# Grouping the linear-attention matmuls of a decoder-step kernel by contraction size

**Profiler page.** One profiled execution on the slowest core, in us unless ns is written; L12 is line 12 of the kernel. 1 busy time (PEld: TensorE's weight loads), 2 busy tenths in 40 slices (PEclk: granted clock), 3 DMA queues, 4 the chain that ended last, 5 costly groups with the idle time before them and its releaser, 6 DMA issues.

```text
span 1515.2 us, 22501 instructions
## 1 busy us (share of the span) xinstructions
PE 1468.8 (97%) x9502; PEld 1430.2 (94%) x9502; DVE 610.0 (40%) x702; ACT 450.7 (30%) x607; POOL 389.8 (26%) x292
## 2 busy tenths in 40 slices
PE   5799999998999999999999999999999999999997
PEld 4799999997799999989999999999999999999997
DVE  3639999996352365552322201112001211022124
ACT  5531153337352343332232301122002211023111
POOL 4754222122502221101212222222222222222220
PEclk9999999999899999999999999999999999999998
DMA  8422151011142341185111111111111111111113
GB/s 294 133 70 63 42 57 43 29 43 43 59 168 97 124 142 43 43 293 195 42 42 56 42 56 42 42 52 45 54 43 42 42 55 42 56 42 42 50 34 112
DMA packets 47293, 114.06 MB, mean 75 GB/s; under 512 B 7656, under 2 KB 23288, under 8 KB 45824
## 3 DMA queue, kind: packets, MB, share of 16 engines
q1 hardware_dynamic: 46480, 108.41, 23.1%
q10 hardware_dynamic: 752, 4.75, 0.8%
HBM read 100.85 MB, written 12.30 MB: 75 GB/s over the span
## 4 chain that ended last, share of the span: by engine, by line
PE 89%; DVE 6%; POOL 2%; ACT 2%; issue 1%; DMA 0%; ACTq 0%; SPq 0%; DVEq 0%
PE ps L1116 58%; PE ps L1217 11%; PE ps L1473 5%; POOL w_split L590 2%; DVE ps L1736 2%; PE ps L1507 2%; PE m L1187 2%; PE ps L1426 1%; PE m L1386 1%; PE ps L1301 1%; PE ps L1303 1%; PE ps L1230 1%; PE ps L1486 1%; PE ps L1605 1%; PE ps L1351 1%
## 5 line engine op out<-in xcount | busy, mean ns | idle before, releaser
L590 POOL TENSOR_TENSOR w_split<-w_raw,w_split 128x512 fp32r<-128x512 f32 x234 | 329.4, 1429 | 1063.4 <-ACT w_split L653 1063.3
L1116 PE MATMUL ps<-a_op,w_split 128*128 128x344 f32 x3240 | 510.1, 319 | 0.0
L1116 PEld LDWEIGHTS ps<-a_op,w_split 128*128 128x128 f32 x3240 | 509.0, 188 | 0.2
L1116 PE MATMUL ps<-b_op,w_split 128*128 128x344 f32 x2304 | 362.6, 319 | 0.0
L1116 PEld LDWEIGHTS ps<-b_op,w_split 128*128 128x128 f32 x2304 | 361.7, 188 | 0.2
L1217 PE MATMUL ps<-a_op,w_split 128*128 128x344 f32 x1440 | 232.9, 321 | 0.0
L1217 PEld LDWEIGHTS ps<-a_op,w_split 128*128 128x128 f32 x1440 | 226.6, 188 | 1.9 <-issue 1.4
L653 ACT ACTIVATE w_split<-w_raw 128x1024 fp32r<-128x1024 f32 x117 | 122.8, 1050 | 249.8 <-PE ps L1116 243.6
L1736 DVE SCALAR_TENSOR_TENSOR ps<-conv_in,par,ps 128x1024 f32<-128x1024 f32 x116 | 149.7, 1290 | 3.6
L2111 DVE SCALAR_TENSOR_TENSOR tmp<-ps,rstd 128x1032 f32<-128x1032 f32 x32 | 39.5, 1233 | 215.1 <-PE ps L1116 203.2
L2121 DVE TENSOR_TENSOR x_res<-x_res,ps 128x1032 f32 x24 | 29.5, 1229 | 230.8 <-PE ps L1116 230.8
(11 more groups left out here) (223 smaller groups left out, 1076.7 us busy)
## 6 DMA issues: line engine op xcount, KB each, us to landing
w_raw<-in_wt SPq DMA_DIRECT2D x117, 512.0 KB, 3.6
cache_b<-in_cache_v SPq DMA_DIRECT2D x8, 1024.0 KB, 12.7
x_in<-in_x ACTq DMA_DIRECT2D x4, 1032.0 KB, 10.2
x_spill<-x_res SPq DMA_DIRECT2D x8, 516.0 KB, 2.6
w_more<-in_wt SPq DMA_DIRECT2D x8, 512.0 KB, 4.1
cache_a<-in_cache_k SPq DMA_DIRECT2D x2, 2048.0 KB, 11.6
cache_b<-in_cache_k SPq DMA_DIRECT2D x2, 2048.0 KB, 10.6
x_res<-in_x SPq DMA_DIRECT2D x1, 3096.0 KB, 13.0
```

The lines of the kernel that those rows point to most:

```text
L590: gp.tensor_tensor(w_split[:, slot, 1, part, :], src, w_split[:, slot, 0, part, :].bitcast(F32), ALU.subtract).then_inc(w_low_done, 1)
L1116: last = pe.matmul(ps[:, b, 0:w], w_split[:, slot, wp, k, :], src[:, k, xp, c0:c0 + w], start=(k == 0 and j == 0), stop=(k == KT - 1 and j ...
```

**Old kernel.**

| what | value |
|---|---|
| PE busy | 1468.8 us, 97% of the span |
| DVE / ACT / POOL busy | 610.0 / 450.7 / 389.8 us |
| mean granted TensorE clock | 0.990 of full |
| scores' products in `outputs` (L1301) | 64 records, 380.9 to 408.9 us |
| states' products in `outputs` (L1303) | 56 records, 383.2 to 409.2 us |
| sample output (L1338) | 32 records, 6.4 us |
| sums of squares (L1351) | 24 records, 9.0 us |
| low parts of the convolution (POOL L606) | 4 instructions, 9.4 us |

**Task.**

```python
# S_t = diag(a_t) S_{t-1} + k_t v_t^T,  o_t = q_t S_t   (chunks with a scan between them)
scores = einsum('bnihd,bnjhd,bnijhd->bnhij', q, k, decay)      # inside a chunk
o_intra = einsum('bnhij,bnjhv->bnihv', scores, v)
chunk_kv = einsum('bnjhd,bnjhv->bnhdv', k_in, v)
def step(S, xs):
    qc, dec, kv = xs
    o = einsum('bihd,bhdv->bihv', qc, S)                       # what earlier chunks add
    return exp(dec)[..., None] * S + kv, o
o = o_intra + o_inter
o = rms_norm(o, gla_g) * silu(r)                               # gated
out = concat([conv_out, o]) @ w_out
```

**Change tried.**

1. `outputs(r)` runs all eight products with the scores first and then all products with the states (four in round 0, eight in the others), instead of one of each in turn. Each bank is opened by its first product and closed by its last. The wait for the states stands between the two groups.
2. `sample_out` swaps its operands. The weights are now 32-column strips of `q_strip` (zeros around two columns of q) and the state moves with 128 columns; four samples go to four 32-row strips of one bank. DVE copies the 128 x 128 result to `o_strip`, PE transposes it (`smp_turn`), and two DVE copies pick the sample columns out of it. `gate_prompt(0)` stands between the two, `gate_prompt(1)` after.
3. DVE no longer fills `small[:, 80:112]` (one memset, two copies) ahead of the scores; POOL zeroes `q_strip` after the layer-norm scale, and DVE puts q into it (two copies) between `state_after(0)` and `state_after(1)`.
4. ACT does all four `key_read` before the four `silu`.
5. POOL makes the sample states before the low parts of the convolution's operands.

```diff
+        q_strip = rstd[:, 0:2 * NS * 38].rearrange("p (a s w) -> p a s w", a=2, s=NS)
+        o_strip = walpha_mask
 # POOL
-            for m in range(CT):
-                gp.wait_ge(operand_high, 16 + m + 1)
-                gp.tensor_tensor(a_op[:, m, 1, :], conv_y[:, m, :], a_op[:, m, 0, :].bitcast(F32), ALU.subtract).then_inc(conv_low, 1)
-
+            gp.wait_ge(conv_normed, CT)
+            gp.memset(q_strip[:, :, :, :], 0.0).then_inc(q_strip_zeroed, 1)
             gp.wait_ge(decays_ready, 1)
...
+            for m in range(CT):
+                gp.wait_ge(operand_high, 16 + m + 1)
+                gp.tensor_tensor(a_op[:, m, 1, :], conv_y[:, m, :], a_op[:, m, 0, :].bitcast(F32), ALU.subtract).then_inc(conv_low, 1)
 # ACT
-            key_read(0)
-            key_read(1)
-            silu(0)
-            key_read(2)
-            silu(1)
-            key_read(3)
-            silu(2)
-            silu(3)
+            for g in range(4):
+                key_read(g)
+            for m in range(CT):
+                silu(m)
 # PE
-                if r >= 1:
-                    pe.wait_ge(state_ready, 4 * (2 * r + 1))
...
+                parts = [(j, 2 * r + j // 2, j % 2, par_) for j in range(4) for par_ in range(2)]
+                for j, c, pair, par_ in parts:
+                    h = 2 * pair + par_
+                    last = pe.matmul(go_bank[r % 2][par_][:, j * C:(j + 1) * C], v_tok[:, c, h * DV:(h + 1) * DV],
+                                     sc_t[:, pair, c, par_, :], start=(j == 0), stop=False)
+                pe.wait_ge(state_ready, 4 * (2 * r + 1))
+                for j, c, pair, par_ in parts:
+                    if c >= 1:
+                        p0 = DK * par_
+                        last = pe.matmul(go_bank[r % 2][par_][:, j * C:(j + 1) * C], state[p0:p0 + DK, c - 1, pair, :],
+                                         q_t[p0:p0 + DK, pair, NS + C * c:NS + C * (c + 1)], start=False, stop=(j == 3))
...
-                    for s in range(NS):
-                        j = pair * NS + s
-                        last = pe.matmul(bank[:, 2 * j:2 * j + 2], st_smp[:, pair, s * DV:(s + 1) * DV],
-                                         small[:, 80 + 2 * j:82 + 2 * j], start=True, stop=True)
+                    for g in range(2):
+                        for j in range(4):
+                            s, w0 = 4 * g + j, 6 - 2 * (2 * pair + g)
+                            last = pe.matmul(bank[32 * j:32 * j + 32, 0:DV], q_strip[:, pair, s, w0:w0 + 32],
+                                             st_smp[:, pair, s * DV:(s + 1) * DV], start=(pair == 0 and g == 0),
+                                             stop=(pair == 1 and g == 1))
+            pe.wait_ge(q_strip_ready, 1)
             fill(("smp", 0), sample_out)
+            pe.wait_ge(strip_read, 1)
+            fill(("smp_turn", 0), lambda bank: pe.transpose(bank[:, 0:P], o_strip[:, :], ident[:, :]))
 # DVE, ahead of the scores
-            link(dve.memset(small[:, 80:112], 0.0))
-            for par_ in range(2):
...
-                link(dve.tensor_copy(dst, q_t[rows, :, 0:NS]))
 # DVE, in the stage
-            for c in range(4):
+            state_after(0)
+            dve.wait_ge(q_strip_zeroed, 1)
+            for par_ in range(2):
+                rows = slice(DK * par_, DK * (par_ + 1))
+                link(dve.tensor_copy(q_strip[rows, :, :, 6 + par_], q_t[rows, :, 0:NS]))
+            dve.engine_nop().then_inc(q_strip_ready, 1)
+            for c in range(1, 4):
                 state_after(c)
...
-            gate_prompt(0)
-            gate_prompt(1)
             wait_full(dve, ("smp", 0))
-            dve.tensor_copy(small[:, 160:192], bank[:, 0:32]).then_inc(sample_out_read, 1)
+            dve.tensor_copy(o_strip[:, :], bank[:, 0:DV]).then_inc(strip_read, 1)
+            gate_prompt(0)
+            wait_full(dve, ("smp_turn", 0))
+            for pair in range(2):
+                src = bank[:, 0:P].rearrange("p (j x a g b) -> p a g j x b", j=4, a=2, g=2, b=2, x=4)[:, pair, :, :, 0, :]
+                dst = small[:, 160 + 16 * pair:176 + 16 * pair].rearrange("p (g j b) -> p g j b", g=2, j=4)
+                link(dve.tensor_copy(dst, src))
+            dve.engine_nop().then_inc(sample_out_read, 1)
+            gate_prompt(1)
             gate_prompt(2)
```

More of the change, by code:

```diff
@@ L89 @@
     [name for p in range(T_OUT) for b in range(NB) for name in SLOTS.get((p, b), ()) if name[0] != "v"]
-    + [("kt", g) for g in range(4)] + [("smp", 0)])}
+    + [("kt", g) for g in range(4)] + [("smp", 0), ("smp_turn", 0)])}
 SLOTS.setdefault((PLACE["in", I_R + 2], 1), []).append(("mean",))
@@ L155, in build @@
         walpha = at("walpha", o2, [RANK, 2 * P])
+        walpha_mask = at("o_strip", o2 - 1024, [P, P])
         o2 += 1024
@@ L292, in build @@
         sample_kq_ready = sem("sample_kq_ready")
+        q_strip_zeroed = sem("q_strip_zeroed")
+        q_strip_ready = sem("q_strip_ready")
+        strip_read = sem("strip_read")
         v_spilled = sem("v_spilled")
@@ L1833, in _ @@
             link(dve.tensor_copy(small[:, 64:80].rearrange("p (a s) -> p a s", a=2), k_t[:, :, 0:NS]))
-            link(dve.memset(small[:, 80:112], 0.0))
-            for par_ in range(2):
-                rows = slice(DK * par_, DK * (par_ + 1))
-                dst = small[rows, 80:112].rearrange("p (a s b) -> p a s b", a=2, b=2)[:, :, :, par_]
-                link(dve.tensor_copy(dst, q_t[rows, :, 0:NS]))
             dve.engine_nop().then_inc(sample_kq_ready, 1)
@@ L1899, in gate_prompt @@
                                          in1=r3, op0=ALU.mult, op1=ALU.mult).then_inc(gla_products, 1)
-            gate_prompt(0)
-            gate_prompt(1)
             bank, b, _ = misc(("smp", 0))
             wait_full(dve, ("smp", 0))
-            dve.tensor_copy(small[:, 160:192], bank[:, 0:32]).then_inc(sample_out_read, 1)
+            dve.tensor_copy(o_strip[:, :], bank[:, 0:DV]).then_inc(strip_read, 1)
+            gate_prompt(0)
+            bank, b, _ = misc(("smp_turn", 0))
+            wait_full(dve, ("smp_turn", 0))
[5 more added lines that the diff above has]
+            gate_prompt(1)
             gate_prompt(2)
```

**After the run.** The edit saved 0.84% of the run time.

The changed kernel took 1502.18 us, median of four runs (1498.98 to 1502.81), against 1516.14 for the kernel before on the same chip: a ratio of 0.9916 (95% interval 0.9905 to 0.9928). The forecast was 1503.3, range 1500.4 to 1511.0. A second measurement, on another chip, gave 1505.10 (six runs, 1500.81 to 1510.60) against 1513.78: 0.9954 (0.9936 to 0.9971). The two intervals do not meet, and on the second chip the changed kernel's runs spread by 9.8 us, those of the kernel before by 3.9. So the size has two questions: where the 14 us came from, and why it does not come out alike each time.

What follows compares the result with a forecast made beforehand. From the output projection on PE was taken to bound the kernel, so an earlier T_OUT brings the end forward equally. 0.4 + 11.5 + 4.6 - 2.9 = 13.6 us off 1516.91 gave 1503.3, range 1500.4 to 1511.

Steps and rivals of the forecast that it cites:

- ahead of the scores: Before the scores: a memset and two copies leave DVE, so PE's wait behind them goes; 0.4 us gained.
- start of round 0 (the copies): Two DVE copies return between `state_after(0)` and `state_after(1)`, 0.38 us and a handover; round 0 at 381.3 instead of 380.9.
- rounds: Grouped products in `outputs`: states' products at 0.11 us each, rounds of 3.1 instead of 6.7; 11.5 gained after start delay.
- sample output: 32 records in strips behind the rounds take 1.8 us instead of 6.4; 4.6 gained.
- way back: Sample output to sums: copy, transposition beside `gate_prompt(0)` (2.0), small copies, squares; 3.7 us, 2.9 lost, bounds 2.2 and 3.3.
- sums of squares: From the sums' start to T_OUT: 8.6 us again, partly at half clock, so 0 change.
- the other cases: States' products in the rounds at 0.22 us each (8.7 gained) or 0.42 (3.9 gained), instead of 0.11.
- serial and drained halves: Rivals in the rounds: no overlap of row halves (0.22 each), 1506.1, chance 0.22; 64-row weights cost 0.42, 1510.9, chance 0.12.
- wholly at half clock: Rival: the clock falls at the end of PE's gap and covers all 24 sums records; 1505.0, chance 0.15.
- the clock stayed up through the rounds: Opposite of the rival that the clock stays low through the rounds: slower, 1523, chance 0.04.
- something expected as covered would be late by 13 us: No-change rival: POOL's states or ACT's reads, taken for covered, come 13 us late; chance 0.03.

Runs made afterwards that it cites:

- e7: The kernel before with only the new grouped `outputs`; 1516.76 us in one run.
- e10: e5 with the old sample output (two columns moving, no strips); 1501.15 us in one run.
- e1: Changed kernel with `gate_prompt(0)` moved behind the reading of the turned sample output; 1500.21 us, 0.9911.
- e0: The changed kernel again, unedited, on another chip; 1505.10 us (six runs), 0.9954.
- e3: Changed kernel with ACT's old order, `key_read` and `silu` interleaved as before; 1504.05 us in one run.
- e8: Changed kernel with POOL's first product of the sample states waiting for DVE's two small copies of q; 1503.15 us (six runs), 0.9927.
- e5: Changed kernel with the gate behind the sample output's reading, DVE's q copies before POOL's first product, and ACT's old order; 1498.10 us, 0.9899.
- e2: Changed kernel with POOL's low parts of the convolution waiting until the sample output is read; 1503.76 us in one run.
- e6: Changed kernel with the old, ungrouped `outputs`, products with scores and state in turn; 1515.86 us in one run.
- e11: Changed kernel with `gate_prompt(0)` as a plain product of two tensors, leaving out the norm's factor for head 0; 1500.43 us in one run.

**Why the prediction was right, and where it was not.**

The total was right to 1.1 us, but one term was wrong by 4.1 and others, with 1.9 us that are not the change's, made up for it. That they cancel is luck. The start of T_OUT in the two profiled executions:

| step | forecast | measured |
|---|---|---|
| ahead of the scores | -0.4 | -0.6 |
| start of round 0 (the copies) | +0.4 | -1.1 |
| rounds | -11.9 | -12.5 |
| sample output | -4.6 | -5.3 |
| way back | +2.9 | +7.0 |
| sums of squares | 0 | -0.1 |
| first input tile, ahead of all that changed | | -1.9 |
| sum | -13.6 | -14.4 |

- **Ahead of the scores.** From the first input tile to the layer-norm scale it is 281.2 us in all ten traces without the fill, and 281.8 in the three with it (before, e7, e10). That the first input tile itself started at 84.9 instead of 86.8 is not the change's: it varies by more from execution to execution.
- **The two copies.** Forecast as 0.38 and a handover. Here they took 0.39, but in other executions 2.0 to 3.3, with round 0 up to 3.2 late. That it started sooner here is the clock, which was back at 1.00 from 373, where before it fell after 376 and the chunk sums took 3.75.
- **The rounds.** The price of the states' products held: four of them take 0.65 from their start to the next work's (379.49 to 380.14), eight take 1.09 (383.85 to 384.94), so four more cost 0.44: 0.11 each, as was taken, where 0.22 and 0.42 were the other cases. A round takes 2.97 to 3.07 from its first record to the next work's (forecast 3.1); the wait for ACT was 0.47 (0.3). Round 0 at full clock gave the rest. The Trainium skill (TensorEngine Tiling (Array Packing), Key Properties) has different tiles loading and multiplying in parallel; the traces agree, at half of the 0.22 that a product with all rows costs.
- **The sample output.** 1.08 for 1.8; the strips alone took less than the 1.3, and of the 0.5 added for the change and the way out next to nothing shows behind them (DVE's copy starts 0.07 after their end). The old form's 0.20 a record, which I put on the weights, is that price at half clock. Before, the clock fell just behind the start of these records, and they ran at it from then on:

```profile
409.50:413.00 3.50, 3.50 (x20) 3.48 (x20) 3.17 (x3) 1.75 (x3) 0.00 (x0) 0.60 0.13 52
413.00:416.00 3.00, 2.93 (x14) 2.84 (x14) 0.03 (x2) 0.00 (x0) 0.00 (x0) 0.50 0.00 0
```
- **The way back: the failed step.** I took 2.0 for the gate "beside POOL", bounded by 2.33. The trace of the kernel before has more of that form, and where POOL runs beside it they take 2.3 as well (L1702, in the row below this point: count, then shortest, median and longest in ns). There each waited for the end of one of POOL's, of 1.3 to 2.3 us. But it is no fixed price: 1.28 alone, and 1.83, 1.92, 3.20 and 6.48 beside the same four POOL instructions. e1 shows that without the gate the hole is 1.8, so the gate is what the forecast mis-sized: it left out that DVE can lose to several of POOL's instructions in turn. In the other three traces with this gate ahead of the sums (e0, e3, e8) the hole is 3.2, 4.5 and 3.3, about the 3.7 forecast. The Trainium skill (SBUF — State Buffer, Who interferes with whom) states the mechanism: DVE and GpSimd share ports under a lock that an instruction holds to its end, and an instruction of DVE that reads two operands from SBUF contends with a GpSimd one that reads SBUF. The traces agree, with 6.48 for 1.28; I had not applied it. The copies, with one operand, are held too (2.00 for 0.39). Waiting for one of POOL's subtractions to its end would have made a bound of some 3.6 for the gate (an estimate: 2.35, a quarter of 9.40, and 1.24); that it can lose to the rest of POOL's row, no row of before showed.

```profile
L1702 DVE SCALAR_TENSOR_TENSOR x_in<-x_in,par,rstd x8: 1285/2306/2315, 58.0 to 83.2; 128x1032 f32<-128x1032 f32 x8
```

- **The sums.** The forecast of a gap that brings the clock down held here: it is 1.00 to 398, and 0.50 from 400 to 406, behind a stretch with one transposition. The Trainium skill (TensorE: Matmul & The Clock Gate, PE-mode transpose) says that a transposition does not count as busy for the clock in the same way; no run here tests it, since one of 0.33 us leaves PE idle for the rest of the gap in any case. With a hole of 1.8 behind dense work (e1, e5) the clock stayed at 1.00 and the sums took 6.8, so beside e1 the long gate cost another 1.7. With holes of 2.6 to 3.3 both happened: 6.8 in e0 and e2, 8.4 to 8.5 in e6, e8 and e11. So for a hole as long as the forecast one, 8.6 was one of two outcomes.

The rivals: serial and drained halves fall with the 0.11; the sums were not wholly at half clock (1.00 from 406); and the clock stayed up through the rounds, but for part of round 0 in some executions (1.7 in e3, 0.9 in e0). That something expected as covered would be late by 13 us is nearly what e7 shows when POOL's order is left as it was (12.3): the parts hang together. The grouping frees 13 us that only POOL's new order lets PE use.

Not settled: what makes the changed kernel take 1510.5 in two of its six runs on the second chip. Against its profiled 1500.8, copies of 3.28 (1.2 more), a gate of 6.48 (4.6 more) and the sums wholly at half clock (10.3, an estimate; 3.5 more) would together add some 9 us, which would nearly be enough; no such execution was profiled, so that is argued and not shown. The spreads point to the gate and do not prove it: without it on the path 3.8 and 4.4 us (e1, e5), with it 7.2 (e8) and 9.8, but also 3.8 in the first measurement. The clock is another candidate: in e8 the three runs above 1505 us have a mean granted clock of 0.986 to 0.988, the other three 0.991 or 0.992. In e0 it does not part them (0.989 at 1500.8 and at 1510.6), and whether a low clock is the cause or comes from longer holes is not shown.

**What to carry to other kernels.**

Group small products by what they do to the array's weights, and when that frees time on one engine, look first at which other engine's list was timed to the old end: here neither half gained anything alone. When a vector instruction with two SBUF operands is moved onto the critical path, let its upper bound be the whole of POOL's list that runs beside it, not one row. Put it behind the work that PE waits for; there even 8.9 us of it cost nothing.

**What the runs showed of the hardware.**

- A DVE instruction that reads two operands beside a row of POOL's ended 1.08 to 1.09 us after the end of one of POOL's in all seven traces in which the first gate ran beside them (1.28 alone). In e0, e1, e3, e8 and e11 that was the instruction that ran when the gate began (1.83 to 3.21 in all). In the changed kernel's profile and in e5 it was the last of the row: two more of POOL's began after the gate and went ahead of it (6.48 and 6.25). What decides between the two is not shown. When the gate gets in between, POOL's is stretched instead: four take 9.4 without, 10.36 to 12.41 with gates between them.
- Copies of 64 x 16 elements, 0.19 each, meet the same: one that begins while POOL's product of 1.9 runs ends with it. So two take 2.0 where only the second began beside the product (e0, e1), 3.3 where each met one (e2, e6), and 0.39 where the product started after the second copy.
- Products on alternating row halves cost 0.11 each in a row, half of 0.22, and a change between 128-row and 64-row weights about 0.20 (0.42 between the products of e6).
- The granted clock fell while PE was busy throughout with records that move two columns: in e10 it is 1.00 to 396 and 0.50 from 398 on, inside the 32 records of the old sample output; before, 0.60 from 409.5 to 413 and 0.50 behind it.
